# A decoder layer on one core: one weight split moved ahead of a square root, an early gelu, and attention without staging copies

**Profile.** One profiled execution on the slowest core, in us unless ns is written; L12 is line 12 of the kernel. 1 busy time (PEld: TensorE's weight loads), 2 busy tenths in 40 slices (PEclk: granted clock), 3 DMA queues, 4 the chain that ended last, 5 costly groups with the idle time before them and its releaser, 6 DMA issues.

```text
span 1722.3 us, 32111 instructions
## 1 busy us (share of the span) xinstructions
PE 1693.1 (98%) x13023; PEld 1615.1 (94%) x13023; DVE 1023.5 (59%) x1192; ACT 844.0 (49%) x1028; POOL 22.0 (1%) x24
## 2 busy tenths in 40 slices
PE   7999999999999999999999999999999999999997
PEld 7999999999999999999888999999888999999885
DVE  5696695444446666656557666665454666666456
ACT  5567566444346666644437444444333444444332
POOL 0000000000000000000000000000000000000000
PEclk9999999999999999999999999999999999999999
DMA  9464453666544444455854555566555555665552
GB/s 310 139 221 155 148 194 123 211 195 208 183 151 150 143 147 147 165 178 195 290 186 160 180 185 193 175 205 226 191 191 191 192 194 194 195 195 194 197 191 78
DMA packets 157142, 317.15 MB, mean 184 GB/s; under 512 B 6008, under 2 KB 11800, under 8 KB 156312
## 3 DMA queue, kind: packets, MB, share of 16 engines
q1 hardware_dynamic: 157080, 316.28, 55.3%
HBM read 314.16 MB, written 2.10 MB: 184 GB/s over the span
## 4 chain that ended last, share of the span: by engine, by line
PE 93%; DVE 3%; ACT 2%; issue 1%; DMA 1%; SPq 0%; DVEq 0%; ACTq 0%
PE bank L285 68%; PE bank L313 20%; PE bank L498 2%; PE bank L569 1%; PE bank L556 1%; ACT s_buf L806 1%; PE bank L297 1%; DMA raw<-in_w_in_dram 1%; DVE s_buf L1048 1%; ACT w_hi L256 0%; PE bank L547 0%; DVE w_lo L264 0%; DVE smax L1052 0%; ACT ln_t L869 0%; PE bank L571 0%
## 5 line engine op out<-in xcount | busy, mean ns | idle before, releaser
L285 PE MATMUL bank<-act_t,w_hi 128*128 128x256 f32 x5952 | 1042.1, 280 | 8.1 <-DVE w_lo L264 8.0
L264 DVE TENSOR_TENSOR w_lo<-raw,w_hi 128x1024 fp32r<-128x1024 f32 (+1 forms) x548 | 688.7, 1271 | 585.5 <-ACT w_hi L256 585.3
L256 ACT ACTIVATE w_hi<-raw 128x1024 fp32r<-128x1024 f32 (+1 forms) x548 | 595.6, 1096 | 724.6 <-PE bank L285 533.0
L285 PEld LDWEIGHTS bank<-act_t,w_hi 128*128 128x128 f32 x5952 | 904.0, 188 | 12.8 <-issue 6.8
L285 PE MATMUL bank<-act_t,w_lo 128*128 128x256 f32 x2976 | 830.0, 279 | 0.0
L285 PEld LDWEIGHTS bank<-act_t,w_lo 128*128 128x128 f32 x2976 | 564.7, 190 | 0.0
L313 PE MATMUL bank<-w_hi,f_t 128*128 128x512 f32 x736 | 227.4, 389 | 0.0
L313 PEld LDWEIGHTS bank<-w_hi,f_t 128*128 128x128 f32 x736 | 138.2, 188 | 28.7
L313 PE MATMUL bank<-w_lo,f_t 128*128 128x512 f32 x368 | 143.2, 389 | 0.0
L285 PE MATMUL bank<-g_t,w_hi 128*128 128x256 f32 x640 | 113.2, 281 | 0.0
L285 PEld LDWEIGHTS bank<-g_t,w_hi 128*128 128x128 f32 x640 | 97.7, 188 | 0.0
(11 more groups left out here) (141 smaller groups left out, 958.9 us busy)
## 6 DMA issues: line engine op xcount, KB each, us to landing
raw<-in_w_in_dram SPq DMA_DIRECT2D x52, 1024.0 KB, 5.1
raw<-in_ffn_w_gate_dram SPq DMA_DIRECT2D x48, 1024.0 KB, 5.1
raw<-in_ffn_w_up_dram SPq DMA_DIRECT2D x48, 1024.0 KB, 5.2
raw<-in_ffn_w_down_dram SPq DMA_DIRECT2D x48, 1024.0 KB, 5.1
raw<-in_w_in_dram SPq DMA_DIRECT2D x32, 1280.0 KB, 6.1
raw<-in_w_rnn_proj_dram SPq DMA_DIRECT2D x16, 1280.0 KB, 6.0
raw<-in_w_attn_proj_dram SPq DMA_DIRECT2D x16, 1024.0 KB, 5.1
raw<-in_w_out_dram SPq DMA_DIRECT2D x16, 1024.0 KB, 5.1
```

Source lines behind the costliest of these rows:

```text
L256: nc.scalar.activation(places(unit + j, slot, size)[0], raw[:, chunk, half:half + size], ACT.Copy)\
L264: nc.vector.tensor_tensor(lo, raw[:, chunk, half:half + size], hi.bitcast(F32), ALU.subtract).then_inc(lo_made, 1)
L285: last = nc.tensor.matmul(dst, w[:, slot, at_ % size:at_ % size + P], moving[:, kt, part, :], start=(kt == 0 and n == 0 and c % 2 == 0), s ...
```

**Starting point.**

- time, median of 3 runs: 1723.44 us (1707.05 to 1726.56)
- profiled execution: time, span: 1724.06 us, 1722.3 us
- busy: TensorE, weight loads, VectorE, ScalarE, GpSimd: 98%, 94%, 59%, 49%, 1%
- granted TensorE clock, mean: 0.997 of full
- chain that ended last, by engine: PE 93%, DVE 3%, ACT 2%, issue 1%, DMA 1%
- GpSimd: 22.0 us busy, 24 instructions

**Reference program.**

```python
proj = x @ w_in                      # -> q | k | v | rnn_x | rnn_y | gate_logits
y_attn = sliding_window_attention(q, k, v, sinks) @ w_attn_proj   # 32 q heads, 4 kv heads of 64, window 128
rx = causal_dwconv(rnn_x)            # width 4, 2560 channels
hr = rg_lru(rx)                      # h[t] = a[t]*h[t-1] + sqrt(-expm1(2*log_a))*(i*x)
y_rnn = (hr * gelu(rnn_y)) @ w_rnn_proj
mix = (g_attn * y_attn + g_rnn * y_rnn) @ w_out
x = layer_norm(ALPHA * x + mix)
f = (gelu(causal_dwconv(x @ ffn_w_gate)) * (x @ ffn_w_up)) @ ffn_w_down
x = layer_norm(ALPHA * x + f)
```

**Modification.** Three edits. In the recurrence, both engines split one more unit before the square root and one fewer behind the scans. At the norm, ScalarE does one gelu on a single column (its result goes to a scratch cell) after step m = 2, and the splits that stood behind steps 2 and 4 stand behind steps 3 and 5. In attention, TensorE takes q, k and v from `q_all`, `k_dup` and `v_all`; GpSimd's sixteen copies and the waits on them are gone, and TensorE's loop of two iterations is unrolled, so that the kv head is a constant.

```diff
-            for g in range(NKV):
-                if g:
-                    pool.wait_ge(scores_done, 8 * g)
-                nc.gpsimd.tensor_copy(q_now[:, 0:2, :], q_all[:, 4 * g:4 * g + 2, :]).then_inc(staged_qk, 1)
-                nc.gpsimd.tensor_copy(k_now, k_dup[:, g, :]).then_inc(staged_qk, 1)
...
-                nc.gpsimd.tensor_copy(q_now[:, 2:4, :], q_all[:, 4 * g + 2:4 * g + 4, :]).then_inc(staged_qk, 1)
-                if g:
-                    pool.wait_ge(pv_done, 8 * g)
-                nc.gpsimd.tensor_copy(v_now, v_all[:, :, HD * g:HD * g + HD]).then_inc(staged_v, 1)
...
             def attention(i, first_head, pp):
+                g = first_head // 8 + i
...
-                    q = q_now[half:half + HD, tile, :]
-                    k = k_now[half:half + HD, :]
+                    q = q_all[half:half + HD, 4 * g + tile, :]
+                    k = k_dup[half:half + HD, g, :]
...
+                    v = v_all[:, :, HD * g:HD * g + HD]
...
-                    nc.tensor.matmul(o_bank[pair][half:half + HD, 0:T], v_now[:, 0, :], probs_t[hh % 2][:, 0:T],
+                    nc.tensor.matmul(o_bank[pair][half:half + HD, 0:T], v[:, 0, :], probs_t[hh % 2][:, 0:T],
...
-                        pe.wait_ge(staged_qk, i * 3 + (3 * first_head // 8 + 2 + pp))
...
-                            pe.wait_ge(staged_v, i + (first_head // 8 + 1))
...
             for name, first_head in (("gr", 0), ("ga", 16)):
-                with pe.Fori(0, 2) as i:
+                for i in range(2):
...
# ScalarE, recurrence
-                refill(i, 16, 0, range(15, 16), last_size)
+                refill(i, 16, 0, range(15, 17), last_size)
                 wait_apart(v_made, i + 1)
                 nc.scalar.activation(group(0), group(0), ACT.Sqrt, scale=2.0 ** 64).then_inc(root_made, 1)
-                refill(i, 16, 0, range(16, 18), last_size)
+                refill(i, 16, 0, range(17, 18), last_size)
...
# ScalarE, norm
                 refill(0, 0, UNITS["out"], LN_REFILLS[m], SLIM)
+                if m == 2:
+                    nc.scalar.activation(ssmall[:, 4, 0:1], lnv[:, 0, 3:4], ACT.Gelu_apprx_tanh)
...
# VectorE, recurrence
-                refill(i, 16, 0, range(15, 16), last_size)
+                refill(i, 16, 0, range(15, 17), last_size)
                 dve.wait_ge(root_made, i + 1)
...
-                refill(i, 16, 0, range(16, 18), last_size)
+                refill(i, 16, 0, range(17, 18), last_size)
...
-LN_REFILLS = [(31,), (), (32,), (), (33,), (), (), ()]
+LN_REFILLS = [(31,), (), (), (32,), (), (33,), (), ()]
```

More of the change, by code:

```diff
@@ L120, in layer_kernel @@
         gate_sig = at("gate_sig", 40960, [P, 4, WIDE])[:, :, SLIM:]
-        q_now = at("q_now", 61440, [P, 4, WIDE])[:, :, SLIM:]
-        k_now = raw_tail[:, 0, 0:T]
-        v_now = raw_tail[:, 0, T:T + TOK * HD].rearrange("p (b d) -> p b d", b=TOK)
         probs_t = [raw_tail[:, 1, 0:3 * P], raw_tail[:, 2, 0:3 * P]]
@@ L198, in layer_kernel @@
         g_prod, g_hi, g_lo = sem("g_prod"), sem("g_hi"), sem("g_lo")
-        staged_qk, staged_v = sem("staged_qk"), sem("staged_v")
         scores_done, scores_taken = sem("scores_done"), sem("scores_taken")
@@ L441, in _ @@
                 nc.gpsimd.memset(lru_w[:, :, :], 0.0).then_inc(lru_zeroed, 1)
-            pool.wait_ge(acc_free, PANELS["kv"] + 3)
-            pool.wait_ge(unit_used, UNITS["gr"] - 2)
-            for g in range(NKV):
-                if g:
-                    pool.wait_ge(scores_done, 8 * g)
-                nc.gpsimd.tensor_copy(q_now[:, 0:2, :], q_all[:, 4 * g:4 * g + 2, :]).then_inc(staged_qk, 1)
-                nc.gpsimd.tensor_copy(k_now, k_dup[:, g, :]).then_inc(staged_qk, 1)
-                if g == 0:
-                    pool.wait_ge(unit_used, UNITS["gr"])
-                nc.gpsimd.tensor_copy(q_now[:, 2:4, :], q_all[:, 4 * g + 2:4 * g + 4, :]).then_inc(staged_qk, 1)
-                if g:
-                    pool.wait_ge(pv_done, 8 * g)
-                nc.gpsimd.tensor_copy(v_now, v_all[:, :, HD * g:HD * g + HD]).then_inc(staged_v, 1)
         @block.tensor
@@ L567, in values @@
                     pe.wait_ge(pt_taken, i * 8 + (first_head + 4 * pp + hh + 3))
-                    nc.tensor.matmul(o_bank[pair][half:half + HD, 0:T], v_now[:, 0, :], probs_t[hh % 2][:, 0:T],
+                    nc.tensor.matmul(o_bank[pair][half:half + HD, 0:T], v[:, 0, :], probs_t[hh % 2][:, 0:T],
                                      start=True, stop=False, skip_group_check=True)
-                    nc.tensor.matmul(o_bank[pair][half:half + HD, P:T], v_now[:, 1, :], probs_t[hh % 2][:, T:3 * P],
+                    nc.tensor.matmul(o_bank[pair][half:half + HD, P:T], v[:, 1, :], probs_t[hh % 2][:, T:3 * P],
                                      start=False, stop=True, skip_group_check=True).then_inc(pv_done, 1)
@@ L585, in between @@
                         turn(1)
-                        if pp == 0:
-                            pe.wait_ge(staged_v, i + (first_head // 8 + 1))
                         values(0)
```

**Estimate beforehand.** TensorE, busy 98% of the span, was taken as the bound. Scans -1.6 us, norm 0 to -0.4 and attention -0.3 summed to about -2 us; the forecast was 1720 us, range 1704 to 1730, with pace changes possible either way.

**After the run.** The kernel now needs 0.61% less time.

The changed kernel takes 1707.19 us (median of 20 runs, 1696.12 to 1725.49) against 1716.4 us for the kernel before in 20 runs (1707.05 to 1734.76). The ratio is 0.9939, 95% interval 0.9911 to 0.9967: 0.6% faster, 9 us where the sum said about 2, and inside the range that was given. Times of either kernel spread over some 28 us, far more than the change is worth, so one pair of runs says nothing here.

A forecast was written before the change was run, and what follows sets the result against it.

The forecast's parts named there:

- the sum: Scans, norm and attention terms added over the whole kernel: about -2 us, 0.1%, with changes of matmul pace left out.
- The term for the scans: End of the recurrence's last group: TensorE's 1.57 us wait for w_lo should go, -1.6 us.
- The three earlier groups show no such wait: Recurrence groups before the last: they use larger units, so TensorE was said not to wait for w_lo there.
- The pace: Matmuls at 0.118 or 0.113 us each: a stage changing pace is worth up to 10 us, either way.
- The early gelu: Norm, ahead of the split after step 2: a table load fits ScalarE's 1.30 us idle time; 0 to -0.4 us.
- Attention: Attention pieces: dropping GpSimd's copies and unrolling the loop gives -0.3 us; TensorE's idle time comes from the softmax.
- The strongest way to be slower: Attention and second feed-forward panels fall to 0.118 us per matmul: about 17 us, 1740 us; over 1% slower had chance 0.05.

**Why the prediction was right in its direction and too small in its sum.**

**The main cause.** The gain is TensorE's waits behind the RG-LRU's scans, where VectorE made the next weight unit's `w_lo` only after the five scans; with that unit split ahead of the square root TensorE runs from 32 to 381 us without a wait. With the old order put back into the changed kernel that stretch took 353.8 us where it takes 348.8, and the kernel 0.9985 of the kernel before (0.9949 to 1.0021), so that no gain was left that can be measured; with the new order as the only change the kernel before fell from 1716.62 to 1709.46 us (0.9952, 0.9915 to 0.9990), 7.2 of the 9.8 us that the whole change gave beside it. The times themselves lie in clusters, and these move by about as much: with the old order put back the three fastest of 12 runs took 1701.5 to 1703.1 us and the next seven 1710.3 to 1714.9; without the early gelu, measured in the same group with the new order, the five fastest took 1696.9 to 1698.1 and the next six 1706.9 to 1709.0.

**The term for the scans was mis-sized: 1.6 us forecast, 5.0 us measured in an execution at the fast pace.** TensorE's matmuls of 256 columns take 113.3 or 117.8 ns each at the same granted clock, here called the fast and the slow pace. The prediction read the wait from one execution at the slow pace. There TensorE is 4% slower, reaches the missing unit later, and stands still for only 1.57 us. At the fast pace it comes sooner: the stretch of matmuls ahead of the wait took 14.3 us instead of 14.8, and the missing split was ready 16.4 us after the start of that stretch in both. With the old order put back TensorE waited 2.14 us behind the last group, three more times for some hundredths of a microsecond (0.19 us of lost matmul time each), and ran the following microseconds at a granted clock of 0.57, where 0.5 is the lower of the clock's two levels, 1.2 GHz. Those are 2.3, 0.6 and about 2.1 us. The profile of the kernel before showed none of this lower clock behind its 1.57 us. The 2.1 us are of one execution: behind the wait of 2.4 to 2.5 us ahead of the first feed-forward unit, which is in all eight traces, the clock fell to 0.5 in two and stayed at 1.00 in six. The Trainium skill, page "TensorE: Matmul & The Clock Gate", section "HAM oscillation — how this bites in real kernels", tells of a kernel whose waits of about 3 to 5 us each brought the clock down to half, so that the matmuls behind them ran slow and the wait cost more than its length. The trace shows the same, with 0.57, behind 2.14 us, which is shorter than the waits that the page tells of.

**"The three earlier groups show no such wait" was wrong.** Behind the first group of the kernel before, TensorE did wait, for 0.03 us at 95.75 us, and that wait was read over because it is short. The pace was 0.113 us ahead of it and 0.118 behind it, and with the slow pace the later groups had time to spare. When the fast pace came back after the wait, as with the old order put back, all three earlier groups waited. The order that hides a unit behind the scans thus lets the fast pace through only with waits.

**The pace was named and left out of the sum; rightly, as far as the runs go.** The prediction said that a stage changes pace by how TensorE enters it, worth up to 10 us for a feed-forward half. That is what the profiles show: 9.9 us gained in the first half, 10.2 lost in the second, between one execution of each kernel. A short transpose behind each feed-forward panel, which waits for nothing, was enough to change it: the panels then took 21.8 or 22.6 us, each at one pace throughout. The pace holds until TensorE's stream of matmuls breaks. It does not come with the edit, since the new order at the scans alone had an execution that was slow from 32 us on without a wait. How much of the 9.2 us comes from fewer breaks, beyond the 5.0 us and the 0.5 to 0.8 us of attention, was not resolved: the pace moves single executions by more.

**The early gelu: 0 to -0.4 us forecast, no difference in the median.** A load of gelu's table at the head of the feed-forward loop delayed a split, and TensorE stood still for 0.2 us before its seventh unit; the prediction had seen only the idle time ahead of the first. Without the early gelu the wait came back and the pace fell to 0.118 us at it, yet the median was 1707.07 us against 1707.19. Taking the wait away does not fix the pace: with the early gelu and without added breaks the first half was slow from its first matmuls in two of four traces. The load took 1.28 us in the trace. The Trainium skill, page "ScalarE: Activation LUTs", section "What ACT_TABLE_LOAD costs", gives 1283 ns and a drain of about 1380 ns besides; the trace agrees with the first and does not show the second, as the load begins 0.02 us behind the instruction ahead of it and the next one 0.01 to 0.02 us behind the load.

**Attention: -0.3 us forecast, -0.5 to -0.8 us measured.** With GpSimd's copies and TensorE's loops put back, attention took 227.5 us where five traces without them have 226.7 to 227.0, both at the fast pace, and TensorE's waits for the softmax were 2.2 us where they are 1.2. Whether the copies or the unrolled loop made the difference was not tried.

**The strongest way to be slower** (attention and the second feed-forward half fall to the slow pace, 1740 us) happened by half in the profile of the changed kernel, whose second half was slow, and was more than made up by the recurrence.

**That the time lay in the range** (1704 to 1730 us) owes to the width of the range, about that of the spread between executions, and not to the sum. The forecast of 1720 us was 12.8 us too high: 7.0 us because it started from the median of three runs, 1723.44 us, where 20 runs gave 1716.4, and 5.8 us because the gain was 9.2 us where the forecast had left 3.4.

**What to carry to other kernels.**

Where an engine that sets the time has some hundredths of a microsecond of waits in a chain, read the pace on both sides of each: the wait's length is not its price. Size a wait from an execution in which the waiting engine runs at its best pace, because a slow pace hides the wait that it will have. And where single executions differ by more than the edit, undo one part at a time, with a dozen runs for each, and compare lengths of the same stage at the same pace.

**What the runs showed that was not expected.**

- Matmuls of 256 columns have two paces at full granted clock, 113.3 and 117.8 ns. Each holds for up to some three thousand matmuls, and in these traces changes only at a break in TensorE's stream, be it a wait of 0.03 us or one transpose. The Trainium skill, page "TensorE: Matmul & The Clock Gate", section "Back-to-back issue gap", gives N / 2.4 + 2.5 ns for N columns as the isolated gap, which makes 109.2 ns for 256 columns by an estimate from that page, and says that a weight load with each matmul bears on the spacing, too. Both paces, with a weight load for each matmul, lie above that figure, and the section tells of no second pace.
- With a transpose behind every feed-forward panel each fourth panel was fast (6 of 24). The settling transpose ahead of the RNN output left the pace as it was in all eight traces; in six of the seven traces without added breaks the second feed-forward half, behind such a transpose, ran at the other pace than the first ended with.
- A wait of 2.14 us left TensorE at a mean granted clock of 0.57 in the 4 us behind it; one of 1.57 us, in another execution, left it at 1.00. Behind 2.4 to 2.5 us ahead of the first feed-forward unit it fell in two of eight traces, so the length of a wait alone did not settle it.
